# The last layer norm's bias on ScalarE chunk by chunk, and a per-chunk wait before the sparse attention's first unit

## The diff under test

ScalarE adds the bias of norm 3, each chunk as soon as VectorE has normalised it, and SyncE stores the output in four pairs of chunks. VectorE no longer adds it for norm 3. The first of the two units of `stream(2, feature_major(xn))` is written out, and its first eight products each wait for their own chunk of `xn` instead of one wait for all eight ahead of the unit.

```diff
-            for half in range(2):
-                sp.wait_ge(out_ready, half + 1)
-                sp.dma_start(out[:, 4 * half:4 * half + 4, :], hT[:, 4 * half:4 * half + 4, :]).then_inc(stored, 16)
-            sp.wait_ge(stored, 32)
+            for b in range(C // 2):
+                pair = slice(2 * b, 2 * b + 2)
+                sp.wait_ge(out_ready, 2 * b + 2)
+                sp.dma_start(out[:, pair, :], hT[:, pair, :]).then_inc(stored, 16)
+            sp.wait_ge(stored, 16 * (C // 2))
...
-            pe.wait_ge(modulated, norms.n * C)
-            stream(2, feature_major(xn))
+            s, u = slot_ready(), open_unit()
+            w = ring[:, s, :].rearrange("p (c n) -> p c n", n=256)
+            for f in range(2):
+                for c in range(C):
+                    if f == 0:
+                        pe.wait_ge(modulated, (norms.n - 1) * C + c + 1)
+                    mm = nc.tensor.matmul(ps[:, u % BANKS, f * T:(f + 1) * T], w[:, c, f * P:(f + 1) * P], xn[:, c, :],
+                                          start=c == 0, stop=c == C - 1)
+            mm.then_inc(unit_done, 1)
+            stream(1, feature_major(xn))
...
+            last = 3
+            for c in range(C):
+                act.wait_ge(normed, last * C + c + 1)
+                A(hT[:, c, :], hT[:, c, :], ACT.Identity,
+                  bias=vecs[:, V_LNB + 8 * last + c:V_LNB + 8 * last + c + 1]).then_inc(out_ready, 1)
...
-                if n < 3:
-                    for c in range(C):
-                        v.wait_ge(modulated, n * C + c + 1)
+                for c in range(C if n < 3 else 0):
+                    v.wait_ge(modulated, n * C + c + 1)
+                if n == 3:
+                    return
                 v.wait_ge(normed, n * C + C)
                 for c in range(C):
                     ins = shifted_chunk(n, c)
-                    if n == 3 and c % 4 == 3:
-                        ins.then_inc(out_ready, 1)
```

## The program it belongs to

```python
def layer_norm(x, g, b):
    xf = x.astype(jnp.float32)
    mu = jnp.mean(xf, axis=-1, keepdims=True)
    var = jnp.mean(jnp.square(xf - mu), axis=-1, keepdims=True)
    return ((xf - mu) * lax.rsqrt(var + LN_EPS) * g + b).astype(x.dtype)

# in second_block, for each layer
    y = peer(h, peer_w_q[layer], peer_keys[layer], peer_u[layer], peer_v[layer])
    x = layer_norm(ALPHA * x + g2 * y, ln_g[layer, 1], ln_b[layer, 1])
    if layer == N_A_LAYERS - 1:
        kv_mod = (c_act @ kv_ada_w + kv_ada_b)[:, None, :]
        kv_sh, kv_sc = jnp.split(kv_mod, 2, axis=-1)
        shared = nsa_shared_kv(x * (1.0 + kv_sc) + kv_sh, nsa_w_kv, cmp_pe, cmp_w1, cmp_b1, cmp_w2)
return x
```

## Where the time went without the edit

| what | value |
|---|---|
| three runs, median (lowest to highest) | 3110.0 us (3107.88 to 3113.18) |
| the profiled execution's own time | 3109.16 us |
| its span in the trace | 3107.5 us |
| TensorE busy | 2933.9 us, 94% of the span |
| VectorE busy | 2071.1 us, 67% |
| ScalarE busy | 1497.4 us, 48% |
| mean granted TensorE clock | 0.972 |
| store traffic from 3104 to 3105 us | 410 GB/s |
| `hot_rows` written (VectorE, norm 1) | from 1964.96 us, for 2.67 us |

### Its profile

How to read it: one execution, slowest core, us unless ns; L and a number is a source line. 1 busy time by engine, 2 the same in 40 slices (tenths; PEclk the granted TensorE clock), 3 DMA queues, 4 the chain that set the end, 5 groups by cost and what they waited for, 6 DMA issues and landing times.

```text
span 3107.5 us, 54015 instructions
## 1 busy us (share of the span) xinstructions
PE 2933.9 (94%) x18026; PEld 2611.4 (84%) x18026; DVE 2071.1 (67%) x3944; ACT 1497.4 (48%) x2837; POOL 60.5 (2%) x118
## 2 busy tenths in 40 slices
PE   8889999889999899999999999898899999999998
PEld 6769887788789799999988888675799999988886
DVE  3326975368965768888976666424378879966666
ACT  2114544134543534448965555114234459955554
POOL 0000100001100000000000000000000000000000
PEclk9999999999999999999999999886999999999999
DMA  6228973379854455553345555530255553355553
GB/s 215 82 75 244 336 258 103 108 209 354 330 170 122 129 164 182 182 182 116 101 153 191 195 190 167 138 109 1 76 176 182 182 169 102 101 183 192 193 194 117
DMA packets 312355, 518.35 MB, mean 167 GB/s; under 512 B 36673, under 2 KB 213185, under 8 KB 311618
## 3 DMA queue, kind: packets, MB, share of 16 engines
q1 hardware_dynamic: 295842, 456.78, 46.3%
q0 software_dynamic: 16416, 60.30, 5.4%
HBM read 515.97 MB, written 1.05 MB: 166 GB/s over the span
## 4 chain that ended last, share of the span: by engine, by line
PE 83%; ACT 7%; DVE 4%; issue 3%; DMA 2%; ACTq 1%; SPq 0%; DVEq 0%
PE ps L894 30%; PE ps L826 10%; PE ps L822 10%; PE ps L823 10%; PE ps L756 3%; PE ps L797 3%; PE ps L871 2%; ACT spread L1771 1%; PE ps L767 1%; DMA tile_ring<-mlp_w_in 1%; ACT spread L1777 1%; ACT hot_pair L1771 1%; PE ps L1354 1%; PE ps L1240 1%; PE ps L1024 1%
## 5 line engine op out<-in xcount | busy, mean ns | idle before, releaser
L822 PE MATMUL ps<-x_high,w_high 128*128 128x256 f32 x3200 | 801.8, 288 | 31.6 <-DVE x_low L2282 16.0
L823 PE MATMUL ps<-x_low,w_high 128*128 128x256 f32 x3200 | 790.6, 284 | 0.0
L822 PEld LDWEIGHTS ps<-x_high,w_high 128*128 128x128 f32 x3200 | 617.9, 193 | 39.7 <-issue 26.1
L1966 DVE TENSOR_TENSOR w_low<-tile_ring,w_high 128x512 fp32r<-128x512 f32 x688 | 471.6, 692 | 266.5 <-ACT w_high L1601 176.5
L823 PEld LDWEIGHTS ps<-x_low,w_high 128*128 128x128 f32 x3200 | 618.9, 193 | 0.3
L826 PE MATMUL ps<-x_high,w_low 128*128 128x256 f32 x3200 | 452.0, 284 | 1.4 <-DVE w_low L2713 1.4
L894 PE MATMUL ps<-w_high,x_high 128*128 128x512 f32 x1376 | 427.8, 392 | 15.6 <-DVE x_low L1961 15.6
L894 PE MATMUL ps<-w_high,x_low 128*128 128x512 f32 x1376 | 426.2, 391 | 0.0
L894 PE MATMUL ps<-w_low,x_high 128*128 128x512 f32 x1376 | 426.1, 391 | 0.0
L1751 ACT ACTIVATE w_high<-tile_ring 128x1024 fp32r<-128x1024 f32 x256 | 269.7, 1054 | 314.9 <-PE ps L826 314.4
L826 PEld LDWEIGHTS ps<-x_high,w_low 128*128 128x128 f32 x3200 | 415.8, 193 | 1.6 <-DVE w_low L2713 1.6
(11 more groups left out here) (338 smaller groups left out, 3235.0 us busy)
## 6 DMA issues: line engine op xcount, KB each, us to landing
tile_ring<-peer_u SPq DMA_DIRECT2D x256, 512.0 KB, 3.3
tile_ring<-peer_v SPq DMA_DIRECT2D x256, 512.0 KB, 3.3
arena<-mod_w POOLq DMA_DIRECT2D x112, 512.0 KB, 5.9
tile_ring<-mlp_w_in SPq DMA_DIRECT2D x64, 512.0 KB, 5.6
tile_ring<-mlp_w_out SPq DMA_DIRECT2D x64, 512.0 KB, 5.7
tile_ring<-ret_w_in SPq DMA_DIRECT2D x48, 512.0 KB, 3.9
tile_ring<-peer_w_q SPq DMA_DIRECT2D x32, 512.0 KB, 4.0
tile_ring<-sb_w_qkv SPq DMA_DIRECT2D x24, 512.0 KB, 3.9
```

The costliest lines, as they stand in the source:

```text
L822: nc.tensor.matmul(dst, cols, x_high[:, c, :], start=c == 0, stop=False)
L823: nc.tensor.matmul(dst, cols, x_low[:, c, :], start=False, stop=False)
L1966: return V.tensor_tensor(w_low[:, k % 2, cols], tile_ring[:, k, cols], w_high[:, k % 2, cols].bitcast(F32), ALU.subtract)
```

## Forecast, written ahead of the run

It took the whole kernel to wait for a layer norm's serial tail in two places: 3.5 us at the sparse attention's start plus 1.7 us at the end, 5.2 us, so 3110.0 goes to 3104.8 us, range 3101.0 to 3109.0.

## Measured

| | before | after |
|---|---|---|
| median of 22 runs (lowest to highest) | 3108.78 us (3105.1 to 3121.14) | 3101.21 us (3095.49 to 3110.11) |
| span of the profiled execution | 3107.5 us | 3100.0 us |
| upstream of the change: norm 1's sums on TensorE start at | 1946.19 | 1944.79 |
| norm 1: start of the reciprocal to the first query unit | 23.33 us | 19.93 us |
| first query unit to the start of norm 3's reciprocal | 1116.78 us | 1116.77 us |

What follows compares the result with a forecast made beforehand.

Steps and rivals of the forecast that it cites:

- Start of the sparse attention: Two units at the sparse attention's start: TensorE starts after one chunk, hardly waits again, both end 3.5 us earlier.
- If the clock needs the same time to come back: Sparse attention's start: condition on the 3.5 us; full clock had returned some 5.5 us after the products began.
- eight at 0.51 us by the rate of its earlier chunks: Kernel's end: ScalarE's bias runs from about 3098.6 to 3102.65, finishing 0.9 us earlier than VectorE's at 3103.5.
- The stores: Kernel's end: last store of 256 KB instead of 512 KB saves 0.65 us; meeting less of an earlier store, perhaps 0.2.
- The way to the other side: Sparse attention's start: stops between first products hold the clock at 0.50; second unit costs 6.9 us more, leaving 3111.7.
- the other way: Sparse attention's start: the shorter pause could keep or bring back the clock sooner, giving up to 3 us more.

## Looking back

### Why the prediction missed: the right two places, too small a sum

It forecast 5.2 us, 3110.0 to 3104.8, and called a result within 0.2% the likeliest (0.56, against 0.38 for faster). Measured were 3101.21 us against 3108.78, faster by 0.26% (0.19 to 0.33). The time lies only just in the range of 3101.0 to 3109.0, and the outcome is not the one that was called likeliest. The main cause of the gain is that two serial tails of eight chunks no longer stand on the path. TensorE starts after one chunk of `xn` instead of eight: 3.4 us, shown with that part alone, where the stage from norm 1's reciprocal to the first query unit went from 23.33 to 19.92 us (the first query unit is the first set of products behind the two units on `xn`). And the last bias runs behind the normalising instead of after it, with smaller stores: 2.7 us, shown with that part alone, where the end, from norm 3's first normalised chunk to the end of the span, went from 9.45 to 6.74 us.

**Start of the sparse attention, forecast 3.5 us: 3.40 measured.** The first product came 3.05 us after the start of the reciprocal instead of 6.40. TensorE did not stop between the products: the clock was at 0.50 (1.2 GHz) for the first 5.75 us, and the first unit took 9.98 us for 16 products while ScalarE gave a chunk every 0.5 us. The forecast counted nothing between ScalarE's first chunk and the first product; the trace has 0.14 us there. The gain was kept to the end: from the first query unit to norm 3 it is 1116.78 us before and 1116.77 after.

**"If the clock needs the same time to come back": the condition was met, but by luck.** The forecast took the clock to return a fixed time after the first product. It came back 5.79 us after the first product before, and 5.75 after. With the first product held back until four chunks were written, it came back after 4.3 us (one execution), and a start that was 1.48 us later cost only 0.76 us. The 3.4 us are therefore the start's and the clock's together; another start could have made them more or less, and nothing in the forecast's working told which.

**The step that failed: the rate of ScalarE's bias at the end, "eight at 0.51 us by the rate of its earlier chunks", from which came 0.9 us.** The last bias came 1.66 us earlier: eight chunks took 3.30 us (0.40 us from one to the next) and not 4.05. The rate was borrowed from the instructions that write `xn`. Those have a scale and a bias column, the new ones only a bias. The groups of ScalarE's instructions in the kernel after (busy us, mean ns of one):

```profile
L1600 ACT ACTIVATE x_high<-arena 128x256 fp32r<-128x256 f32 x48 | 18.7, 402 | 4.4 <-DVE arena L2392 4.1 <-DVE arena L2742 0.3
...
L1737 ACT ACTIVATE xn<-hT,mods 128x256 f32<-128x256 f32 x8 | 4.0, 588 | 2.3 <-DVE hT L2429 2.3
...
L1891 ACT ACTIVATE hT<-hT,vecs 128x256 f32<-128x256 f32 x8 | 3.3, 494 | 2.3 <-DVE hT L2429 2.3
```

At equal shape none, two and one column cost 402, 588 and 494 ns: 0.09 us for each (the first group also writes another float form, fp32r, so the step from none to one rests on it less firmly). The Trainium skill, "ScalarE: Activation LUTs", section "What ACT_TABLE_LOAD costs", states the same (about 93 ns for each per-partition pointer operand, and an overlap of about 93 ns back to back); this trace agrees, with 94 ns between the last two groups, and eight of 588 ns that took 4.04 us instead of 4.70. What decides it is a run of its own: with a scale column added to the bias instructions and nothing else changed, the eight took 4.04 us instead of 3.30, and the end 0.59 us more. Without it ScalarE nearly keeps VectorE's pace, 3.26 us for eight chunks, and ends 0.56 us behind it.

**The stores, forecast 0.85 us: 1.04 measured.** Its 0.65 us for the smaller last store measured 0.50, shown with halves put back (the end took 7.25 us against 6.75). Its 0.2 us for meeting less of an earlier store measured 0.54: with halves in both, the time from the last bias to the end of the span was 3.97 us with VectorE's bias and 3.43 with ScalarE's. With pairs in both it was 3.61 and 2.93. That the wider spacing of the issues does this is argued; no run changed the spacing alone.

**The way to the other side, stops between the products that keep the clock at 0.50 through both units, did not happen:** the second unit took 6.91 us, full speed. Nor did the other way, a clock that is kept or comes back sooner and gives up to 3 us more: the clock was down to 0.50 before the products began all the same, and counted from the first product it came back after 5.75 us instead of 5.79.

**What stays open.** The failed step does not close the gap. The stages sum to 6.1 us, which is 0.196% of 3108.78 and still just within the bound of 0.2%; the times say 8.1, with an interval from 5.9 to 10.3. Of the 3.6 us between the forecast and the measured median, 1.2 are the starting point (3110.0 from three runs, 3108.78 from 22), 0.9 the stages, and 1.5 are in no stage that the change touches. Of the 7.5 us between the two profiled spans 1.4 lie ahead of the change. They are spread and not the change's effect: of eight profiled executions with the same work up to there, seven reached it between 1944.26 and 1946.37 us and one at 1953.89; the kernel with the whole change and a scale column came at 1946.37, later than the kernel before at 1946.19.

The mean granted clock of the executions says where to look for the excess. Of 23 further executions of the kernel before, taken in the session of the experiments, 8 had a mean clock of 0.970 or less and took 3110.3 to 3120.3 us; of the 22 of the kernel after, 2 had. At an equal mean clock the two kernels are closer: 3105.8 us (3 executions) against 3101.0 (11) at 0.973, and 3107.8 (10) against 3103.2 (4) at 0.972. That is 4.6 to 4.8 us; with about 1 us more for the 3.4 us of low clock that the change itself takes away (an estimate: half a step of 0.001, and a step was worth 2 us between those rows) it comes near the 6.1 us of the stages. So the excess goes with a lower clock elsewhere in some executions. Whether the change makes those rarer or chance did is open.

### What to carry to other kernels

Where a wait for a whole operand stands on the chain, the gain of waiting for its first piece is the producer's time for the other pieces, provided the consumer is then the slower of the two. Here that held at the lower clock level, with about 0.86 us a product (twice the 0.43 of the full level) against 0.5 us a chunk, and by these figures it would not have held at the full level. The clock can take back or add to such a gain: the start 1.48 us later cost only 0.76 us. A rate is taken from an instruction with the same operands, not only the same shape: one more per-partition column made 0.49 us into 0.59 us and cost 0.6 us at the end of this kernel. For gains of a few microseconds in three thousand, set stages of the traces against each other: the times alone scattered by 16 us.

### What was not expected of the hardware

**The clock's low stretch came in two lengths.** In all eight profiled executions it fell about 2.5 us (2.5 to 2.6) after TensorE's last product before the pause ahead of the sparse attention. It lasted 10.2 us in the two where the pause was 6.95 us long, and 6.8 us in the six where the pause was 3.6 or 5.1 us long. So the earlier start took 3.4 us off the low stretch, and the start held back until four chunks took off as much, though it came 1.5 us later.

**The attention in the middle differs from one execution to the next.** Stretch 2090 to 2195 us, TensorE of the kernel before, of the one with the end alone, and of the one with four chunks awaited (busy, granted clock, DMA share, GB/s):

```profile
2090.00:2195.00 105.00, 89.97 (x469) 0.76 0.00 1
```

```profile
2090.00:2195.00 105.00, 90.33 (x453) 0.72 0.00 1
```

```profile
2090.00:2195.00 105.00, 89.53 (x503) 0.84 0.04 11
```

With clocks of 0.76, 0.72 and 0.84 the middle took 1116.8, 1120.3 and 1105.8 us. All of the difference lies early in the middle: from the first query unit to ScalarE's squares of norm 2 it is 236.2, 239.8 and 225.3 us, and from there to norm 3's reciprocal 880.6, 880.5 and 880.5. TensorE is busy for 90 of the 105 us of that stretch, and how much of it falls on the lower level differs between executions, with up to 14.5 us of difference in the middle, more than twice what the stages give this change. The kernel with the end alone has the same instructions up to there as the kernel before, so its 3.5 us are no effect of an edit; for the 11 us of the one with four chunks awaited, a single execution cannot tell. Six of the eight profiled executions had the same 1116.7 to 1116.8 us.
